# A chunked RWKV-7 scan with its round reordered, and its copies out of PSUM split by bank

### What does this kernel compute?

```python
def wkv7_scan(r, w, k, v, kk, a, s0, reverse):
    def step(S, inp):
        r_t, w_t, k_t, v_t, kk_t, a_t = inp
        sa = jnp.einsum('bhij,bhj->bhi', S, -kk_t)
        S = (S * w_t[:, :, None, :] + sa[..., None] * (kk_t * a_t)[:, :, None, :]
             + v_t[..., None] * k_t[:, :, None, :])
        y = jnp.einsum('bhij,bhj->bhi', S, r_t)
        return S, y
    xs = tuple(jnp.swapaxes(t, 0, 1) for t in (r, w, k, v, kk, a))
    s_final, ys = lax.scan(step, s0, xs, reverse=reverse)
    return jnp.swapaxes(ys, 0, 1), s_final
...
y_f, bonus_f, s_f = rwkv7_direction(r_h, k, v_h, kk, decay[:, :, 0], a_rate[:, :, 0], k_a, r_k, s_f0, False)
y_b, bonus_b, s_b = rwkv7_direction(r_h, k, v_h, kk, decay[:, :, 1], a_rate[:, :, 1], k_a, r_k, s_b0, True)
```

### What does the change do?

Six things change in the scan. (1) In a round, the first products of all three groups come first, then the second products of all three. (2) ScalarE copies the first bank of each group and VectorE the second, in place of both banks by ScalarE for two groups and by VectorE for the third; each `t_step` waits for both. (3) Jobs of the next tile get a table for each engine: TensorE's stand after the first or the second products, VectorE's ahead of its copies. The copy of parameters and the table load become a job of their own, ahead of the rounds; the second direction's scan moves two rounds earlier; `KT0` moves into the last round, `KA1` and `KB1` ahead of the chain. (4) The last T of the middle group is copied by VectorE, of the other two by ScalarE. (5) The chain takes latent chunk 0 before the context chunk, and `Xs` has two sets of buffers. (6) The context state is turned and copied out within the chain, and the pair steps take their four banks in another order; fills are placed anew.

```diff
@@ -459,20 +459,22 @@
     HALVES = (slice(0, HD), slice(HD, P))
     PER_ROUND = 3
 
-    (J_DEC0, J_DEC1, J_RATE0, J_RATE1, J_SCAN0, J_SQ, J_SUB0, J_NORM, J_VT, J_KK, J_ST, J_KA0, J_EXPA, J_KB0, J_EXPB, J_OPA0,
-     J_OPB0, J_SCAN1, J_SUB1, J_EXPC, J_KA1, J_EXPD, J_KB1, J_OPA1, J_OPB1, J_BON, J_KT0, J_BT0, J_KT1, J_BT1, J_BONUS) = range(31)
+    (J_CUR, J_DEC0, J_DEC1, J_RATE0, J_RATE1, J_SCAN0, J_SQ, J_SUB0, J_NORM, J_VT, J_KK, J_ST, J_KA0, J_EXPA, J_KB0, J_EXPB, J_OPA0,
+     J_OPB0, J_SCAN1, J_SUB1, J_EXPC, J_KA1, J_EXPD, J_KB1, J_OPA1, J_OPB1, J_BON, J_KT0, J_BT0, J_KT1, J_BT1, J_BONUS) = range(32)
     BEFORE_TURNS, TURNS = range(J_KT0), (J_KT0, J_BT0, J_KT1, J_BT1, J_BONUS)
-    SLOTS = (((J_DEC0,), (J_DEC1,), (J_RATE0,)), ((J_RATE1,), (J_SCAN0, J_SQ), (J_SUB0, J_NORM)),
-             ((J_VT, J_KK), (J_ST, J_KA0), (J_EXPA, J_KB0)), ((J_EXPB, J_OPA0), (), (J_OPB0,)),
-             ((), (J_SCAN1,), (J_SUB1,)), ((J_EXPC,), (J_KA1,), ()))
-    CHAIN_AT = {0: (J_KT0, J_EXPD, J_KB1), 1: (J_BT0, J_OPA1), 2: (J_OPB1, J_BON)}
+    PE_JOBS = (((J_DEC0,), (J_DEC1,)), ((J_RATE0,), (J_RATE1,)), ((J_NORM,), (J_VT,)), ((J_ST,), ()), ((), ()), ((), (J_KT0,)))
+    ACT_JOBS = ((J_DEC0, J_DEC1), (J_RATE0, J_SQ, J_RATE1), (J_NORM, J_VT), (J_ST, J_EXPA, J_EXPB), (), ())
+    DVE_JOBS = ((), (J_SCAN0,), (J_SUB0, J_SCAN1), (J_KK, J_KA0), (J_KB0, J_OPA0), (J_SUB1, J_OPB0))
+    PE_CHAIN = {1: (J_BT0,)}
+    ACT_CHAIN = {CT: (J_KT0, J_EXPC), 1: (J_BT0, J_EXPD)}
+    DVE_CHAIN = {CT: (J_OPA1,), 1: (J_OPB1,), 2: (J_BON,)}
     PAIR_AT = {3: J_BT1, 4: J_BONUS}
     N_BONUS, N_GATE = 5, 6
     JOBS = (J_DEC0, J_DEC1, J_RATE0, J_RATE1, J_NORM, J_VT, J_ST) + TURNS
     NJ = len(JOBS)
 
     latent = lambda dr, n: n if dr == 0 else CT - 1 - n
-    CHAIN = [CT, 0, 1, 2, 3]
+    CHAIN = [0, CT, 1, 2, 3]
 
     with ExitStack() as ctx:
         sb = lambda n, s, dt=F32: ctx.enter_context(nc.sbuf_tensor(n, s, dt))
...
@@ -509,7 +511,8 @@
         Mq = M.rearrange("p g q n -> p g (q n)")[:, :, 0:3 * 2 * HD].rearrange("p g (e h n) -> p g e h n", e=3, h=2)
         state_in = [sb(f"state_in{n}", [P, P]) for n in range(2)]
         S = [[sb(f"S{m}{n}", [P, P]) for n in range(2)] for m in range(2)]
-        Sctx, Sfirst, Xs = [[sb(f"{x}{n}", [P, P]) for n in range(2)] for x in ("Sctx", "Sfirst", "Xs")]
+        Sctx, Sfirst = [[sb(f"{x}{n}", [P, P]) for n in range(2)] for x in ("Sctx", "Sfirst")]
+        Xs = [[sb(f"Xs{n}{dr}", [P, P]) for dr in range(2)] for n in range(2)]
         state_out = sb("state_out", [P, 2, P])
         F = [ctx.enter_context(nc.psum_tensor(f"ps_scan{n}", [P, 1024], F32)) for n in range(4)]
         bank = lambda n: F[n // 2][:, n % 2 * 512:(n % 2 + 1) * 512]
...
@@ -519,7 +522,7 @@
         turned_T = lambda b: pair(b)[:, :, across(b):2 * across(b)]
         both = lambda b: pair(b)[:, :, 0:2 * across(b)]
         zt = lambda b: ZT[:, GROUPS[b][0] * 4 * P:GROUPS[b][1] * 4 * P].rearrange("p (k n) -> p k n", k=2)
-        b_pair = lambda p: bank((0, 2, 1, 3)[p % 4])
+        b_pair = lambda p: bank((2, 0, 3, 1)[p % 4])
         b_m = lambda h: bank(4 + h)
         b_chain = lambda dr, c: bank((4 if c == CT else 2) + dr)
 
...
@@ -768,15 +771,19 @@
                     act.wait_ge(s_g, i + 1)
                     act.activation(gT[:, :], ps, ACT.Copy).then_inc(s_gs, 1)
 
+            def chain_jobs(n, i, m, last):
+
+                if not last:
+                    for job in ACT_CHAIN.get(n, ()):
+                        front(job, i + 1, 1 - m)
+
             def part(i, n, kind):
 
                 for dr in range(2):
                     c = latent(dr, n) if n < CT else CT
                     if kind == "X":
                         act.wait_ge(s_x, i * 2 * NT + 2 * CHAIN.index(n) + dr + 1)
-                        if CHAIN.index(n):
-                            act.wait_ge(s_u, i * 2 * NT + 2 * CHAIN.index(n) - 1 + dr)
-                        act.activation(Xs[dr][:, :], b_chain(dr, c)[:, 0:P], ACT.Copy).then_inc(s_xs, 1)
+                        act.activation(Xs[CHAIN.index(n) % 2][dr][:, :], b_chain(dr, c)[:, 0:P], ACT.Copy).then_inc(s_xs, 1)
                     if kind == "U":
                         act.wait_ge(s_u, i * 2 * NT + 2 * CHAIN.index(n) + dr + 1)
                         act.activation(U(dr, c), b_chain(dr, c)[:, P:2 * P], ACT.Copy).then_inc(s_us, 1)
...
@@ -794,34 +801,39 @@
                             front(PAIR_AT[n], i, m)
                     else:
                         front(TURNS[n], 0, 0)
+                    if n == 2 and not last:
+                        front(J_CUR, i + 1, 1 - m)
                 for rd in range(TOP):
-                    for b in range(2):
+                    for b in range(NGR):
                         act.wait_ge(s_z, i * NS + NGR * rd + b + 1)
-                        act.activation(zt(b), both(b), ACT.Copy).then_inc(s_zt, 1)
-                    for b in range(NGR):
-                        if not last:
-                            for job in SLOTS[rd][b]:
-                                front(job, i + 1, 1 - m)
-                        if rd == TOP - 1:
-                            act.wait_ge(s_dtt, i * NS + NGR * rd + b + 1)
-                            for dr, hs in enumerate(HALVES):
-                                src = products(b)[hs].rearrange("p h (c n) -> p c h n", n=P)[:, :, :, 0:HD]
-                                ins = act.activation(TT[hs, CHUNKS[b], 2 * dr:2 * dr + 2, HALVES[1 - dr]], src, ACT.Copy)
-                            ins.then_inc(s_full, 1)
-                for n in CHAIN:
+                        act.activation(zt(b)[:, 0, :], both(b)[:, 0, :], ACT.Copy).then_inc(s_zt, 1)
+                    if not last:
+                        for job in ACT_JOBS[rd]:
+                            front(job, i + 1, 1 - m)
+                for b in (0, 2):
+                    act.wait_ge(s_dtt, i * NS + NGR * (TOP - 1) + b + 1)
+                    for dr, hs in enumerate(HALVES):
+                        src = products(b)[hs].rearrange("p h (c n) -> p c h n", n=P)[:, :, :, 0:HD]
+                        ins = act.activation(TT[hs, CHUNKS[b], 2 * dr:2 * dr + 2, HALVES[1 - dr]], src, ACT.Copy)
+                    ins.then_inc(s_full, 1)
+                part(i, 0, "X")
+                part(i, CT, "X")
+                part(i, 0, "U")
+                part(i, CT, "U")
+                chain_jobs(CT, i, m, last)
+                for n in (1, 2, 3):
                     part(i, n, "X")
                     part(i, n, "U")
-                    if not last:
-                        for job in CHAIN_AT.get(n, ()):
-                            front(job, i + 1, 1 - m)
-                if not last:
-                    front(J_KT1, i + 1, 1 - m)
+                    chain_jobs(n, i, m, last)
+                    if n == 1:
+                        act.wait_ge(s_so, i + 1)
+                        act.wait_ge(s_sout, 64 * i + 64)
+                        act.activation(state_out[:, :, :], bank(5)[:, 0:2 * P].rearrange("p (e n) -> p e n", e=2), ACT.Copy).then_inc(s_sos, 1)
                 act.wait_ge(s_ygo, 16 * i + 16)
                 act.wait_ge(s_y, i + 1)
                 act.activation(y, F[0][:, 0:TOK], ACT.Copy).then_inc(s_ys, 1)
-                act.wait_ge(s_so, i + 1)
-                act.wait_ge(s_sout, 64 * i + 64)
-                act.activation(state_out[:, :, :], bank(5)[:, 0:2 * P].rearrange("p (e n) -> p e n", e=2), ACT.Copy).then_inc(s_sos, 1)
+                if not last:
+                    front(J_KT1, i + 1, 1 - m)
 
             act.dma_start(w_dec[:, :], d["w_decay_up"][0].rearrange("e r c -> (e r) c")[:, 0:P]).then_inc(s_wup, 16)
             act.dma_start(w_rate[:, :], d["a_up"][0].rearrange("e r c -> (e r) c")[:, 0:P]).then_inc(s_wup, 16)
...
@@ -900,6 +912,8 @@
                         p = NPROB * n + 2 * dr + h
                         hs = slice(h * HD, (h + 1) * HD)
                         out = b_pair(p)
+                        if p == 1 and i > 0:
+                            pe.wait_ge(s_ys, i)
                         if p >= 4:
                             pe.wait_ge(s_am, i * NG * NPROB + p - 3)
                         pe.matmul(out[:, 0:2 * P], K[dr][hs, g * P:(g + 1) * P], AR[m][dr][hs, g, :, :], start=True, stop=True)
...
@@ -949,10 +963,8 @@
 
             def t_step(i, n):
                 b, l = steps[n]
-                if b < 2:
-                    pe.wait_ge(s_zt, 2 * (i * TOP + l - 1) + b + 1)
-                else:
-                    pe.wait_ge(s_zt2, i * TOP + l)
+                pe.wait_ge(s_zt, i * NS + n + 1)
+                pe.wait_ge(s_zt2, i * NS + n + 1)
                 pe.sem_inc(s_pe_turn, 1)
                 for c, p in enumerate(range(*GROUPS[b])):
                     for dr in range(2):
...
@@ -975,11 +987,11 @@
 
             def chain_jobs(n, i, m, last):
 
-                if not last:
-                    for job in CHAIN_AT.get(n, ()):
+                for job in PE_CHAIN.get(n, ()):
```

(97 more changed lines are left out.)

### What does the profiler show before the change?

One profiled execution on the slowest core, in us unless ns is written; L12 is line 12 of the kernel. 1 busy time (PEld: TensorE's weight loads), 2 busy tenths in 40 slices (PEclk: granted clock), 3 DMA queues, 4 the chain that ended last, 5 costly groups with the idle time before them and its releaser, 6 DMA issues. The chain is left out here.

```text
span 2534.4 us, 54545 instructions
## 1 busy us (share of the span) xinstructions
PE 2319.9 (92%) x24572; PEld 1385.3 (55%) x24572; DVE 916.5 (36%) x1586; ACT 603.8 (24%) x1104; POOL 322.7 (13%) x389
## 2 busy tenths in 40 slices
PE   6999998588888988888899589999999999999997
PEld 4999997466666666666875233333333333333333
DVE  3344310556556556563445312222122221111214
ACT  2122211345445435443301001111111111111111
POOL 0000000224224324322005100000000000000000
PEclk8999999699999998999999699999999999999998
DMA  9363232001000000000831699999999999999984
GB/s 359 112 237 124 87 119 93 22 6 54 20 11 29 25 5 29 25 5 8 281 130 58 254 393 404 399 390 403 386 402 387 400 391 399 389 399 388 398 306 166
DMA packets 181007, 538.04 MB, mean 212 GB/s; under 512 B 13382, under 2 KB 54054, under 8 KB 180648
## 3 DMA queue, kind: packets, MB, share of 16 engines
q1 hardware_dynamic: 176872, 523.17, 54.0%
q0 software_dynamic: 2976, 10.16, 1.9%
q10 hardware_dynamic: 928, 1.23, 0.2%
HBM read 504.15 MB, written 30.38 MB: 211 GB/s over the span
## 5 line engine op out<-in xcount | busy, mean ns | idle before, releaser
L1856 PE MATMUL ps_h_lat<-w_piece,xT 128*64 128x512 f32 x2048 | 457.1, 599 | 9.7 <-DVE hidden L1982 7.5
L1856 PEld LDWEIGHTS ps_h_lat<-w_piece,xT 128*64 128x64 f32 x2048 | 145.9, 138 | 314.2 <-issue 314.2
L1881 PE MATMUL ps_y_lat<-w_piece,hiddenT 128*64 128x512 f32 x1024 | 232.6, 596 | 0.0
L1865 PE MATMUL ps_h_ctx<-w_piece,xT 128*16 128x512 f32 x2048 | 226.1, 593 | 0.0
L1976 DVE TENSOR_TENSOR hidden<-sigmoid_lat,ps_h_lat 64x1024 f32<-64x1024 f32 x32 | 39.1, 1222 | 506.5 <-ACT sigmoid_ctx L1748 506.5
L325 PE MATMUL ps_in<-hT_hi,w_in_hi 128*128 128x320 f32 x752 | 173.5, 312 | 2.6 <-issue 2.6
L325 PE MATMUL ps_in<-hT_hi,w_in_lo 128*128 128x320 f32 x752 | 172.1, 310 | 0.0
L325 PE MATMUL ps_in<-hT_lo,w_in_hi 128*128 128x320 f32 x752 | 171.8, 310 | 0.0
L679 POOL TENSOR_TENSOR Mo<-x,levels_sb 128x256 f32<-128x256 f32 x200 | 141.3, 733 | 100.6 <-PE ps_scan L947 100.5
L1881 PEld LDWEIGHTS ps_y_lat<-w_piece,hiddenT 128*64 128x64 f32 x1024 | 70.0, 137 | 137.7 <-issue 137.1
L1746 ACT ACTIVATE sigmoid_lat<-ps_h_lat 64x1024 f32<-64x1024 f32 x32 | 32.6, 1019 | 469.7 <-PE ps_h_lat L1856 469.7
(11 more groups left out here) (309 smaller groups left out, 3403.8 us busy)
## 6 DMA issues: line engine op xcount, KB each, us to landing
w_piece<-in_w_e SPq DMA_DIRECT2D x192, 2048.0 KB, 15.0
w_ada<-in_w_ada SPq DMA_DIRECT2D x12, 2048.0 KB, 15.5
w_in_raw<-in_w_in SPq DMA_DIRECT2D x23, 1024.0 KB, 6.2
rkv_scratch<-projected SPq DMA_DIRECT2D x24, 320.0 KB, 6.4
rkv_T<-rkv_scratch SPq DMA_DIRECT2D x7, 960.0 KB, 4.9
gates_scratch<-projected SPq DMA_DIRECT2D x16, 320.0 KB, 6.8
gate_sb<-gates_scratch SPq DMA_DIRECT2D x8, 640.0 KB, 6.8
x<-in_x_sample SPq DMA_DIRECT2D x8, 512.0 KB, 12.3
```

Of the source, the lines that this page charges most:

```text
L1856: last = pe.matmul(psA[rows, cs], x[:, k, A], w[:, q, cs], start=(k == 0), stop=(k == KD - 1))
L1865: last = pe.matmul(psB[GRP[g], :], x[:, k, B], w[:, q, c * 512:(c + 1) * 512], start=(k == 0), stop=(k == KD - 1))
L1881: last = pe.matmul(psY[rows, :], hT[:, f, A], w[:, q, c * 512:(c + 1) * 512], start=(hf == 0 and f == 0), stop=(hf == 1 and f == FK - 1))
```

### What were the times without the change?

| | before |
|---|---|
| measured, median of 3 | 2534.36 us (2531.35 to 2536.26) |
| the profiled execution | 2536.24 us, span 2534.4 us |
| TensorE (PE) busy | 2319.9 us, 92% |
| VectorE (DVE) busy | 916.5 us, 36% |
| ScalarE (ACT) busy | 603.8 us, 24% |
| GpSimd (POOL) busy | 322.7 us, 13% |

### What was predicted before the run?

The prediction took TensorE's own work plus the waits between its small steps to bound a tile. Its terms, 2.4 + 1.5 + 1 + 1.5 = 6.4 us a tile, 51 us for eight, gave 2483 us, range 2458 to 2512.

### Faster or slower?

Run time went down by 1.0%.

The changed kernel takes 2507.74 us (median of 5, 2503.13 to 2516.57), against 2534.36 us before (median of 5, 2529.99 to 2536.26). The ratio is 0.990, with a 95% interval of 0.988 to 0.992: 25 us less by the ratio and 27 us by the medians, where 51 us was forecast.

The account below looks back on a forecast made before the run.

Parts of the forecast that it names:

- The wait for the sigmoid job goes, 2.4 us a tile: In the rounds: moving the next tile's parameter copy and table load ahead of them removes a 2.4 us TensorE hold-up per tile.
- The border wait for the state copy goes, 1.5 us: At the border between tiles: turning the state within the chain removes TensorE's wait for its copy, 1.5 us a tile.
- The chain starts 1 us earlier: At the chain's start: its first product needs only one group's T, not all 2.13 us of copies, saving about 1 us.
- Z and T copied bank by bank give 1.5 us a tile: In the rounds: waiting 0.68 us for the slower half-copy, not 1.02 us, saves 1.5 us a tile, limited by VectorE.
- The strongest way to the other side, rounds 1.5 us longer by VectorE's jobs and copies: Each round 1.5 us longer, 9 us a tile against 5 us saved, giving 2566 us; chance of slower by over 0.2%: 0.08.

### Why the direction was right and the size wrong

**Main cause.** The change removed two waits of TensorE as forecast, but its copies of Z and T on VectorE made a new one: VectorE runs its work in order, and the copy stood behind work for other tiles. In the changed kernel TensorE idled for about 1.5 us in round 1 and 2.3 us in round 6 of each tile, with ScalarE's half of the copy long done. With ScalarE copying the second bank too, in these two rounds alone and nothing else altered, the kernel took 2462.4 us in place of 2507.7. With no copy of Z or turned T on VectorE in any round it took 2447.7 us. So with the jobs in this order the bank-by-bank split lost about 60 us of what the rest of the change gives.

The forecast was a sum of four steps, 6.4 us a tile. In the traces a tile went from 92.1 to 87.8 us, 4.3 us less, and step by step:

- *The wait for the sigmoid job goes, 2.4 us a tile.* Right in kind, too small. The kernel before with this part alone took 2506.1 us, 28 us less, as much as the whole change. Round 1 fell by 3.7 us, of which 2.2 us is the gap itself; the rest is that TensorE had run at a lower clock behind the gap (32 products in 1.13 us, in 0.69 us without it). It applies to seven tiles and not to the eight of the sum, since the last has no next one to prepare.
- *The border wait for the state copy goes, 1.5 us.* Right: 1.54 us before, none after, at seven borders and not at eight. The kernel before with this part alone took 2520.7 us, 14 us less.
- *The chain starts 1 us earlier.* Nearly: from the last product of the rounds to the first of the chain took 2.04 us before and 1.37 us after, 0.7 us less.
- *Z and T copied bank by bank give 1.5 us a tile.* This step failed, in its sign: it cost about 2.2 us a tile. It held that the 0.68 us of the slower copy is what TensorE would see in place of 1.02 us. The prediction had seen that VectorE would be filled nearly to the length of a round, and worked with totals: 5.2 to 6.1 us of work, so a small gain. What decided was where in its order the copy stands. In round 6 of one tile the first product ran at 974.13 us, ScalarE copied at 974.24, and VectorE at 977.11, after 3.3 us of jobs that nobody awaited yet. The early parameters alone had brought the six rounds to 37.2 us a tile; the whole change has 40.2 us, of which 0.8 us is work moved in from the chain. With ScalarE making all these copies, wide and at 1.02 us each, the six rounds took 35.2 us: the new order of products and jobs did pay, and the split by bank more than used it up. The Trainium skill's page "PSUM — Partial Sum Buffer", section "Engine vs sequencer instructions", says that VectorE's queue is strictly first in, first out; the trace agrees, as VectorE's copy began at 977.11 us, right behind the end of its last job at 976.97.
- *The strongest way to the other side, rounds 1.5 us longer by VectorE's jobs and copies.* This was the mechanism at work, but in two of six rounds (about 1.5 and 2.3 us) and not in each, and so it halved the gain and did not turn it.
- *Where the clock came in.* The prediction gave it no term. Over the scan the granted clock was 0.94 before and 0.95 after the change, and of 29 us gained there 7.3 us was shorter busy time (641.5 to 634.2 us), so it explains a small part of the measured gain. It nearly doubled what the lost part was worth: with the two waits gone it was 0.99, and of some 41 us gained in the scan 20.3 us was shorter busy time for the same 13096 instructions (634.2 to 614.0 us), and 20.7 us idle time (69.8 to 49.0 us). The granted clock stood at one of two levels (1.2 and 2.4 GHz, shares of 0.5 and 1). In round 1 of one tile before, it was 1.00 from 680 to 686 us and 0.50 from 687 to 693, right behind a gap of 2.4 us.

A further kind of idle time is in no step of the sum: gaps of up to 2.65 us in the middle of a group of products, with no wait in the program there. In the changed kernel they cost a mean of 0.9 us a tile in round 2, and others stand in round 5; the kernel before has them in rounds 4 and 5, up to 1.65 us. The traces show what ends them: TensorE starts again 1.2 to 1.6 us after the landing of a 16 KB packet on the DMA queue that carries instructions (told below). What remains open is why such packets come late at these places, and what the kernel would take without them.

### What carries over to other kernels?

Ask of each copy that another engine awaits what stands ahead of it in its own engine's order, and not only how much work that engine has in all: a slower copy on an engine that is free (1.02 us on ScalarE) beat a pair of faster ones of which one stood in a queue. Where several small changes go into one kernel, run the cheapest alone first: here it gave all of the net gain, and the expensive one hid a loss. And price an idle gap of TensorE at more than its length where rows behind it show the lower clock: here seven gaps of 2.2 us were worth 28 us, and 3.4 us of gaps a tile were worth 45 us, 1.7 to 1.9 times their length.

### What did the runs show of the hardware beyond that?

The clock fell less often once gaps of one to two microseconds were gone: taking away some 3.4 us of gaps a tile raised the granted clock of the whole scan from 0.95 to 0.99, and shortened the chain, in which no wait changed, by 2 us a tile. Not every such gap brings a fall. In the changed kernel the gap of 2.08 us before 890.5 us was followed by a chain at 0.90 that took 28.4 us, and the one of 2.07 us before 977.9 us by a chain at 1.00 that took 26.0 us.

The gaps of TensorE with no wait in the program end with the arrival of instructions. This is the longest, in round 2 of the changed kernel's second tile (start us, length us), and the packet of the instruction queue that the DMA view shows for 591.9 to 593.0 us (packets, MB, share):

```profile
591.41 0.33 PE L952 MATMUL ps_scan<-TT_diag,Mo 64*64 64x64 f32 x4
594.39 0.83 PE L952 MATMUL ps_scan<-TT_diag,Mo 64*64 64x64 f32 x28 [2.65 <-issue]
```

```profile
q8 instruction: 1, 0.02, 6.3%
```

The packet landed at 593.0 us and TensorE went on at 594.39, 1.4 us later. In the traces of all seven kernels there are 51 gaps of over 0.8 us between two products of the same line of the rounds, and every one ends 1.2 to 1.6 us after a packet of that queue landed. The packets come 3.3 to 11.9 us apart in the changed kernel's scan (104 of them), so by chance 1 gap in 16 would do so. Which engine a packet is for the trace does not say. Two of the falls of the clock there, at 594.8 and 861.0 us, stand right behind such gaps.

Most of VectorE's operations from SBUF to SBUF were slower while GpSimd worked. The four scaled states took 0.71 us (median) beside GpSimd's masking of `Mo`, which ran from 941.03 us on, and 0.28 us where GpSimd was idle; passes over 640 columns took 1.22 to 1.24 us beside its copies of T in round 6, and 0.82 us elsewhere in the chain. Copies out of PSUM kept their 0.68 us beside it. One pass between SBUF tensors is an exception: `G_centred`, beside the same copies of T, kept its usual 0.83 us in four of seven tiles (at 973.85 us among them) and took 0.99 to 1.28 us in the others. This bears on the main cause. Ahead of the copies of round 1 the scaled states and the bonus took 2.90 and 1.15 us, against 1.12 and 0.82 us with GpSimd idle; the 2.1 us between is, as an estimate from these rows, more than the whole gap of 1.60 us that TensorE had there. The Trainium skill's page "SBUF — State Buffer", section "Terms", says that VectorE and GpSimd arbitrate for one pair of ports and that the loser blocks for a whole instruction; the 0.71 us against 0.28 us agree with that.
